# Key projections of six blocks made two blocks at a time with 512 moving columns, and the order of work around them

## What was changed

The keys of blocks 2 to 7 are projected for two blocks at once: a key unit then has 512 moving columns and fills a bank of PSUM. The values of both blocks of such a pair come first, then the keys of the pair. The last key unit of a pair tells after each input tile that it has been read (`ring_read`), and ScalarE writes this tile's high part of the next pair's first block there; the values wait for each tile of their block's low part. A block is loaded in two halves of the input tiles. The order of ScalarE's work in a block, the value unit after which `stats` is asked for, and the places of the gates' matmuls, of the first head's maxima, its turn and its spread are moved too.

```diff
 FIRST = AT["pool", 0]
-STATS_AFTER = {0: 3, BLOCKS - 2: 2}
+STATS_AFTER = {b: 3 for b in range(0, BLOCKS, 2)}
+KEY_GROUPS = [(0,), (1,)] + [(b, b + 1) for b in range(2, BLOCKS, 2)]
 STAGING = (0, 2, 3, 4, 5)
...
-FIRST_MAX = {0: {2: [0], 3: [1], 4: [2], 5: [3], 6: [4], 7: [5]}, 1: {1: [6], 2: [7], 3: [8], 4: [9], 5: [10], 6: [11]},
-             2: {1: [12], 3: [13], 4: [14], 5: [15], 6: [16]}}
-FIRST_TURN, FIRST_SPREAD = (3, 2), (3, 5)
+FIRST_MAX = {1: {6: [0], 7: [1]}, 2: {0: [2], 1: [3], 2: [4, 5], 3: [6], 4: [7], 5: [8, 9], 6: [10], 7: [11]},
+             3: {0: [12], 1: [13], 2: [14, 15], 3: [16]}}
+FIRST_TURN, FIRST_SPREAD, GATES_AT = (3, 4), (3, 6), (1, 2)
...
+        def group_cols(g):
+            first, last = xs(KEY_GROUPS[g][0]), xs(KEY_GROUPS[g][-1])
+            n = sum(xs(b)[1] for b in KEY_GROUPS[g])
+            return slice(first[0].start, last[0].stop), n, slice(first[2].start, last[2].stop)
...
-                if b:
-                    sp.wait_ge(xlo_done, KT * (b + 1))
-                    sp.wait_ge(sq_done, b + 1)
-                sp.dma_start(x_raw[:, :, 0:n], i_["x0"] if b == 0 else i_["xb"][b - 1]).then_inc(x_landed, 16)
+                for part, (k0, k1) in enumerate(OWN_PARTS):
+                    if b:
+                        sp.wait_ge(xlo_done, KT * b + k1)
+                        sp.wait_ge(sq_done, b + 1)
+                    sp.dma_start(x_raw[:, k0:k1, 0:n], i_["x0"][:, k0:k1, :] if b == 0 else i_["xb"][b - 1][:, k0:k1, :]) \
+                        .then_inc(x_landed[part], 16)
...
             def block_squares(b):
-                act.wait_ge(x_landed, 16 * (b + 1))
+                for part in range(2):
+                    act.wait_ge(x_landed[part], 16 * (b + 1))
                 squares(x_sq, x_raw, block_cols(b)[1], b + 1)
             def x_hi(b):
                 ring, n, _ = xs(b)
-                act.wait_ge(x_landed, 16 * (b + 1))
                 if b == 0:
                     act.wait_ge(stats_done, 1)
                     act.wait_ge(xlo_done, KT)
-                if b > 1:
+                if b in (2, 3):
                     act.wait_ge(proj_done, K_UNIT + PAIRS * (b - 1))
                     act.wait_ge(v_done, units_before(b - 1))
                 for k in range(KT):
+                    if k in (0, KT // 2):
+                        act.wait_ge(x_landed[k // (KT // 2)], 16 * (b + 1))
+                    if b >= 4:
+                        g = b // 2
+                        if k < KT - 1:
+                            act.wait_ge(ring_read, (KT - 1) * (g - 2) + k + 1)
+                        else:
+                            act.wait_ge(proj_done, K_UNIT + PAIRS * (g + 1))
                     nc.scalar.activation(xT.hi[:, k, ring], x_raw[:, k, 0:n], ACT.Copy, scale=const("g1", k)) \
...
             for b in range(BLOCKS - 1):
-                block_squares(b + 1)
-                x_hi(b + 1)
-                early = 2 if b in STATS_AFTER else 0
-                values_out(b, part=range(early))
-                root(rstd[:, xs(b + 1)[0]], b + 2)
-                values_out(b, part=range(early, 6))
+                factor_of_next = rstd[:, xs(b + 1)[0]]
+                if b % 2 == 0:
+                    x_hi(b + 1)
+                    block_squares(b + 1)
+                    values_out(b, part=range(2 if b == 0 else 3))
+                    root(factor_of_next, b + 2)
+                    values_out(b, part=range(2 if b == 0 else 3, 6))
+                elif b == 1:
+                    block_squares(b + 1)
+                    x_hi(b + 1)
+                    root(factor_of_next, b + 2)
+                    values_out(b)
+                else:
+                    block_squares(b + 1)
+                    values_out(b)
+                    x_hi(b + 1)
+                    root(factor_of_next, b + 2)
             values_out(BLOCKS - 1, query_hi)
...
-            def keys_out(b, m):
-                ring, n, pos = xs(b)
-                u = K_UNIT + PAIRS * b + m
-                dve.wait_ge(rstd_done, b + 2)
+            def keys_out(g, m):
+                ring, n, pos = group_cols(g)
+                u = K_UNIT + PAIRS * g + m
+                dve.wait_ge(rstd_done, KEY_GROUPS[g][-1] + 2)
                 dve.wait_ge(proj_done, u + 1)
...
                 token_factors(b + 1)
-            x_lo(BLOCKS - 1)
-            factors(BLOCKS - 1)
-            token_factors(BLOCKS - 1)
+            x_lo(3)
+            factors(3)
+            token_factors(3)
+            for g in range(2, len(KEY_GROUPS) - 1):
+                for m in range(PAIRS - 1):
+                    keys_out(g, m)
+                x_lo(2 * g)
+                keys_out(g, PAIRS - 1)
+                dve.wait_ge(proj_out, K_UNIT + PAIRS * (g + 1))
+                for b in (2 * g, 2 * g + 1):
+                    if b % 2:
+                        x_lo(b)
+                    factors(b)
+                    token_factors(b)
...
                     .then_inc(f_step, 1)
-            keys_out(BLOCKS - 2, 2)
+            keys_out(len(KEY_GROUPS) - 1, 0)
             dve.wait_ge(f_summed, 1)
...
             dve.wait_ge(gate_done, 6)
-            keys_out(BLOCKS - 2, 3)
-            for m in range(PAIRS):
+            for m in range(1, PAIRS):
                 for x in [x for after_k in FIRST_MAX.get(m, {}).values() for x in after_k]:
                     maxima(0, x)
                 if m == FIRST_TURN[0]:
                     tops(0)
                 if m == FIRST_SPREAD[0]:
                     shifts(0)
-                keys_out(BLOCKS - 1, m)
+                keys_out(len(KEY_GROUPS) - 1, m)
             for h in range(HEADS):
...
-            def project(ps, w, w0, moving, between=None):
+            def project(ps, w, w0, moving, between=None, read=None):
                 for k in range(KT):
                     mm = split_products(ps, w, w0, moving, [k], k == 0, k == KT - 1)
                     if k == KT - 1:
                         mm.then_inc(proj_done, 1)
+                    elif read:
+                        mm.then_inc(read, 1)
                     if between:
...
-            def keys(b, m, between=None):
-                c0, n, _ = block_cols(b)
-                u = K_UNIT + PAIRS * b + m
+            def keys(g, m, between=None):
+                ring, n, _ = group_cols(g)
+                u = K_UNIT + PAIRS * g + m
                 pe.wait_ge(proj_out, u - 1)
-                if b == 0:
+                if g == 0:
                     pe.wait_ge(*lo_sem(AT["k", m]))
                 if m == 0:
-                    pe.wait_ge(xlo_done, KT * (b + 2))
+                    pe.wait_ge(xlo_done, KT * (KEY_GROUPS[g][-1] + 2))
                 w, w0 = weights(AT["k", m])
-                project(proj_ps[u % 2][:, 0:n], w, w0, lambda p, k: xT.part(p)[:, k, c0:c0 + n], between)
+                read = ring_read if m == PAIRS - 1 and 2 <= g < len(KEY_GROUPS) - 1 else None
+                project(proj_ps[u % 2][:, 0:n], w, w0, lambda p, k: xT.part(p)[:, k, ring], between, read)
             def values(b):
-                if b >= BLOCKS - 2:
-                    pe.wait_ge(xlo_done, KT * (b + 2))
                 for v, (t, e) in enumerate(V_UNITS):
...
                     for k in range(KT):
+                        if b >= 2 and v == units_before(b):
+                            pe.wait_ge(xlo_done, KT * (b + 1) + k + 1)
                         for y, (a, c) in enumerate(PASSES):
...
                     stats(own_sq, UN, 0)
-            for b in range(BLOCKS - 2):
+            for b in range(2):
                 for m in range(PAIRS):
                     keys(b, m)
                 values(b)
-            values(BLOCKS - 2)
-            values(BLOCKS - 1)
-            def gates(k):
-                if k == 1:
-                    flat = fz[:, :, :].rearrange("p t h -> p (t h)")
-                    sums_before = ftot[:, 0:TILES - 1, :].rearrange("p t h -> p (t h)")
-                    pe.wait_ge(f_step, 12)
-                    nc.tensor.matmul(turn_ps[:, 0:TILES * HEADS], tri[:, :], flat, start=True, stop=True)
-                    nc.tensor.matmul(turn_ps[:, HEADS:TILES * HEADS], ones[:, :], sums_before, start=False,
-                                     stop=True, skip_group_check=True).then_inc(f_summed, 1)
+            for g in range(2, len(KEY_GROUPS)):
+                for b in KEY_GROUPS[g]:
+                    values(b)
+                if g < len(KEY_GROUPS) - 1:
+                    for m in range(PAIRS):
+                        keys(g, m)
+            def gates():
+                flat = fz[:, :, :].rearrange("p t h -> p (t h)")
+                sums_before = ftot[:, 0:TILES - 1, :].rearrange("p t h -> p (t h)")
+                pe.wait_ge(f_step, 12)
+                nc.tensor.matmul(turn_ps[:, 0:TILES * HEADS], tri[:, :], flat, start=True, stop=True)
+                nc.tensor.matmul(turn_ps[:, HEADS:TILES * HEADS], ones[:, :], sums_before, start=False,
```

(16 more changed lines are left out.)

## What the kernel has to compute

```python
h = jnp.concatenate([meta, x], axis=1)
z = rmsnorm(h, norm1_g) @ w_in
q, k, v = z[..., :512], z[..., 512:1024], z[..., 1024:1536]   # 8 heads of 64
f_logit = z[..., 1536:1544] + b_f
u = z[..., 1544:]
a = forgetting_attention(q, k, v, f_logit)
p = multiscale_pool(u, w_pool, pool_scale)
h = h + jnp.concatenate([a, p], axis=-1) @ w_out
up = causal_dwconv(rmsnorm(h, norm2_g) @ w_up, conv_w, conv_b)
h = h + (jax.nn.silu(up[..., :2688]) * up[..., 2688:]) @ w_down
y = rmsnorm(h, normf_g)[:, N_META:]
```

## Where the time went without the edit

| | before |
|---|---|
| time, median of 3 | 574.43 us (572.7 to 574.76) |
| the profiled execution's own time | 573.65 us |
| its span | 571.8 us |
| spans of the 8 cores | 569.1 to 571.8 us |
| granted TensorE clock, by core | 0.994 to 0.998 |
| TensorE (PE) busy | 545.1 us, 95% |
| VectorE (DVE) busy | 374.2 us, 65% |
| ScalarE (ACT) busy | 283.7 us, 50% |
| GpSimd (POOL) busy | 109.5 us, 19% |
| TensorE's share of the chain that ended last | 81% |

### Profiler output for the unedited kernel

One profiled execution on the slowest core, in us unless ns is written; L12 is line 12 of the kernel. 1 busy time (PEld: TensorE's weight loads), 2 busy tenths in 40 slices (PEclk: granted clock), 3 DMA queues, 4 the chain that ended last, 5 costly groups with the idle time before them and its releaser, 6 DMA issues.

```text
span 571.8 us, 10543 instructions; the slowest of 8 cores (569.1 to 571.8 us)
## 1 busy us (share of the span) xinstructions
PE 545.1 (95%) x4120; PEld 516.7 (90%) x4120; DVE 374.2 (65%) x700; ACT 283.7 (50%) x544; POOL 109.5 (19%) x84
## 2 busy tenths in 40 slices
PE   1989999999999999999999999998999999999995
PEld 1979999999999999988888888998999999999994
DVE  3888734324323634766666765679999988988973
ACT  6644543251341656167777668465455344344313
POOL 1030753330302312336454330000000000000000
PEclk9989999999999999999999999999999999999998
DMA  8945112102022001111221151656556665565501
GB/s 226 313 131 164 35 43 75 56 20 75 1 75 76 19 1 37 38 38 39 75 75 39 38 172 45 192 185 190 194 182 214 191 194 175 186 187 178 175 1 73
DMA packets 24016, 63.22 MB, mean 111 GB/s; under 512 B 1824, under 2 KB 11168, under 8 KB 23328
## 3 DMA queue, kind: packets, MB, share of 16 engines
q1 hardware_dynamic: 23968, 62.55, 35.9%
HBM read 57.27 MB, written 1.05 MB: 102 GB/s over the span
## 4 chain that ended last, share of the span: by engine, by line
PE 81%; DVE 8%; ACT 4%; DMA 4%; issue 2%; SPq 0%; DVEq 0%; ACTq 0%
PE bank L1247 35%; PE bank L1319 17%; PE bank L1531 10%; PE bank L1405 8%; PE bank L1347 3%; PE bank L1395 3%; PE bank L1396 2%; DMA x_raw<-in_x 2%; DMA own_raw<-in_x_own 2%; DVE slot_k_lo L876 1%; DVE xT_lo L890 1%; PE bank L1366 1%; DVE slot_v_lo L876 1%; ACT xg_hi L823 1%; DVE slot_own_lo L876 1%
## 5 line engine op out<-in xcount | busy, mean ns | idle before, releaser
L1319 PE MATMUL bank<-WV_hi,xT_hi 128*128 128x260 f32 x272 | 78.2, 288 | 0.0
L1319 PE MATMUL bank<-WV_hi,xT_lo 128*128 128x260 f32 x272 | 77.0, 283 | 0.0
L1319 PE MATMUL bank<-WV_lo,xT_hi 128*128 128x260 f32 x272 | 76.8, 282 | 0.0
L718 ACT ACTIVATE prob<-bank,gate 128x260 f32<-128x260 f32 (+3 forms) x136 | 55.3, 425 | 39.0 <-PE bank L1396 33.2
L1247 PE MATMUL bank<-xT_hi,WK_hi 128*128 128x256 f32 (+1 forms) x256 | 73.1, 286 | 0.1
L1247 PE MATMUL bank<-xT_lo,WK_hi 128*128 128x256 f32 (+1 forms) x256 | 72.3, 282 | 0.0
L1247 PE MATMUL bank<-xT_hi,WK_lo 128*128 128x256 f32 (+1 forms) x256 | 72.0, 281 | 0.0
L1405 PE MATMUL bank<-prob,V 128*65 128x260 f32 (+3 forms) x272 | 68.0, 333 | 0.0
L519 POOL TENSOR_TENSOR x_sq<-x_sq 128x1024 f32<-128x1024 f32 (+5 forms) x24 | 36.4, 1517 | 122.2 <-ACT x_sq L649 121.0
L1319 PEld LDWEIGHTS bank<-WV_hi,xT_hi 128*128 128x128 f32 x272 | 51.2, 188 | 0.2
L1319 PEld LDWEIGHTS bank<-WV_lo,xT_hi 128*128 128x128 f32 x272 | 51.2, 188 | 0.2
(11 more groups left out here) (206 smaller groups left out, 1536.3 us busy)
## 6 DMA issues: line engine op xcount, KB each, us to landing
raw_late<-in_w_gate SPq DMA_DIRECT2D x21, 512.0 KB, 3.4
raw_late<-in_w_value SPq DMA_DIRECT2D x21, 512.0 KB, 3.7
raw_late<-in_w_down SPq DMA_DIRECT2D x21, 512.0 KB, 3.5
x_raw<-in_xb SPq DMA_DIRECT2D x7, 1024.0 KB, 6.0
K<-K SPq DMA_DIRECT2D x8, 516.0 KB, 4.2
raw_late<-in_w_out SPq DMA_DIRECT2D x5, 512.0 KB, 6.6
raw_first<-in_w_v SPq DMA_DIRECT2D x3, 520.0 KB, 4.2
raw_first<-in_w_q SPq DMA_DIRECT2D x3, 512.0 KB, 11.0
```

The lines of the kernel that those rows point to most:

```text
L718: nc.scalar.activation(prob[s % PROBS][:, c0:QN], score_ps[s % 3][:, c0:QN], ACT.Exp, scale=SCALE, bias=gate[:, n, h:h + 1]).then_inc(exp_ ...
L1319: mm = nc.tensor.matmul(v_ps[v % 4][:, 0:VH], xT.part(a)[:, k, f0:f0 + P], WV.part(c)[:, w0:w0 + VH], start=k == 0 and y == 0, stop=k == K ...
```

## Measured

Run time went up by 3.0%.

The changed kernel takes 592.55 us (median of 5) against 574.43 us: 18.1 us longer, a ratio of 1.0305 with a 95% interval of 1.0282 to 1.0328. One of its five executions took 602.66 us with the cores of one die at a lower clock; the other four took 590.0 to 593.3 us, with a median of 592.0, and the ratio is theirs. The forecast of 584 us had the sign, not the size. The profiled execution took 590.0 us; its slowest core has a span of 588.0 us, 16.2 more than before.

What follows compares the result with a forecast made beforehand. The prediction took TensorE, paced by moving columns, to bound the projection stage. From 574.4 us, less 0.8 for wider matmuls, plus waits of 5.4, 3.6 and 1.5, it reached 584.1; it predicted 584 us, between 579 and 588.

Steps and rivals of the forecast that it cites:

- the wider matmul: Key projection of two joined blocks: about 0.003 us saved for each of 288 matmuls, 0.8 us in all.
- The 0.2345 us: Predicted start-to-start time of a 512-column key matmul, from 2.58 / 11, against 0.237 us for two of 256 columns.
- writing the ring behind the last key unit: Splitting x behind the last key unit itself was claimed to cost nothing.
- Which loop gets too tight: Loop around the one x_raw buffer: squares must be summed before each block's statistics matmul; TensorE waits, 5.4 + 3.6 us.
- blocks 4 and 6: Squares follow the previous block's root: sums take 8.4 us against 5.7 of value units, about 2.7 us waiting, twice (5.4).
- blocks 5 and 7: Late second half load: sums end near 18.8 us against 17.0 for TensorE, 1.8 us of waiting, twice (3.6).
- The forecast's way to 573.6 us: Half loads and earlier conversion put squares ahead of TensorE in every block, leaving only the 0.8 us; faster had chance 0.05.
- The gates: Prefix sums end 10.0 us after the last value unit, matmuls asked for at 7.7: about 1.5 us more waiting.
- 574.4 - 0.8 + 5.4 + 3.6 + 1.5: Time before, less wider matmuls, plus waits in blocks 4 and 6, in 5 and 7, and at the gates: 584.1 us.

## Looking back

### Why the prediction was right in its sign and wrong in its size

**The main cause of the 18.1 us** is that TensorE stands still in a stage where it had waited 0.9 us in all. The new order asks for the statistics of blocks 4 to 7 before the sums of their squares are ready, four waits of 10.1 us on the slowest core, and at the gates for 2.0 and 1.2 us more; after three of these six waits its clock ran at half, for 5.1 us of loss. With the sums on GpSimd cut to 0.95 us, which leaves out most of them, and all else of the change kept, the kernel took 579.46 us instead of 592.55. With the gates' matmuls four input tiles later, the first maxima later and GpSimd's split of the first head's keys behind the gates as well it took 575.83 us, against 574.13 us for the kernel before beside it.

**That the wider matmul gains almost nothing** was right. The forecast said 0.8 us in all; 96 matmuls of 512 columns took 22.30 us, and 192 of 256 took 22.80 in the kernel before and 22.68 in the changed kernel with each key matmul split in two, so 0.4 to 0.5 us for each pair of blocks, 1.2 to 1.5 in all. The 0.2345 us that the forecast took from the MLP's matmuls was 0.232 here. Time goes with the columns, and the 288 weight loads that were saved bought no more than this. Splitting all 512-column matmuls in two left the time as it was (591.18 us).

**That writing the ring behind the last key unit costs nothing** was right: the values start 0.24 us after the start of that unit's last matmul, the usual distance.

**Which loop gets too tight** was right, its terms less so. For blocks 4 and 6, whose squares wait for the root of the block before, 2.7 us of waiting were forecast each, and 2.12 and 1.38 measured. Block 6's is short because TensorE came late itself: it ran at half clock in the two value units ahead. The one core that did not, waited 2.14 us there; the other seven 0.6 to 1.4. For blocks 5 and 7, where the load decides, 1.8 us were forecast, and 3.67 and 2.96 measured. The mis-sized term there is the load: its second half was to land 10.5 us after the last key unit began, and landed 12.7 and 12.1 us after, 5.9 and 5.2 us from issue. In the row below ScalarE waits 2.49 us for the second half of block 5 (timeline of ScalarE, slowest core of the changed kernel). The four together were forecast as 9.0 us and measured as 10.1, close by luck: 5.4 came out as 3.5 and 3.6 as 6.6. The forecast's way to 573.6 us, half loads that put the squares ahead of TensorE in every block, did not come: each of the eight cores had all four waits.

```profile
149.03 1.71 ACT L692 ACTIVATE xT_hi<-x_raw,small 128x256 fp32r<-128x256 f32 x4 [0.28 <-DMA x_raw<-in_xb]
153.23 1.72 ACT L692 ACTIVATE xT_hi<-x_raw,small 128x256 fp32r<-128x256 f32 x4 [2.49 <-DMA x_raw<-in_xb]
154.85 1.90 ACT L658 ACTIVATE x_sq<-x_raw 128x2048 f32<-128x2048 f32 x1
```

**The gates** were forecast to wait 1.5 us more than before; the wait for the prefix sums was 2.0 us where it had been 0.4, so this term was right (the forecast's own figures, 10.0 - 7.7 less the 0.4 of before, give 1.9; the sums ended 9.8 us after the last value unit and were asked for at 7.8). Not foreseen was what came next: on two of the eight cores, the slowest one among them, the division of the gates on VectorE took 4.4 to 4.5 us in place of 0.23, and TensorE waited 1.2 us for it. Rows of it stand in the last section.

**The step that failed** is the sum itself, which priced a wait at its own length: 574.4 - 0.8 + 5.4 + 3.6 + 1.5 has no term for the clock behind a wait. On the slowest core three stretches of half clock made the waits 5.1 us dearer, and on the mean of the eight cores 4.9. Smaller misses add to it: the waits for the loads of blocks 5 and 7 (3.6 forecast, 6.6 measured, partly made up for by the other two) and the 1.2 us for the gates' division. Filling five of the waits with useless matmuls left the sums as late as they were, kept the mean clock at 0.994 or more on every core of the profiled execution and brought the kernel from 592.55 to 586.0 us. These some 6 us show that the clock costs, but are not its exact price: the wait for the gates' division went with them on the two cores that had it, and some of the time that the clock gave back went into longer waits. The Trainium skill, in "TensorE: Matmul & The Clock Gate", section "What's actually happening", states that activity is what releases the throttle and that the two levels are 1.2 and 2.4 GHz. The trace agrees: 260 columns in 0.217 us behind a wait are 1.2 GHz, and the distance was 0.12 us otherwise, a little more than half.

The account on the slowest core: 10.1 for the sums, 3.2 - 0.4 at the gates, 5.1 for the clock, less some 1.3 for the wider matmuls, is 16.7 us; the span grew by 588.0 - 571.8 = 16.2. These are the slowest cores of two executions, and not the same core. In the mean of the eight cores it is 8.4 + 1.9 + 4.9 - 1.3 = 13.9 of a growth of 586.2 - 570.7 = 15.5 us; the last 1.6 us lie outside these terms. Of the cores each had its own set of slow stretches, and the time is that of the slowest one: spans were 581.9 to 588.0 us where they had been 569.1 to 571.8. The profiled execution was the fastest of the changed kernel; in the median one the slowest core had 590.6 us.

### What to carry to other kernels

Before joining matmuls to make them wider, read the start-to-start distance at both widths: where it goes with the columns, there is nothing to win, and the order that the joining forces is all that is bought. A reordering on an engine with no idle time is priced by the slack of each result that it asks for: the time from when it is ready to when it is wanted, and not the idle time of the engine that makes it. Here the sums of a block had been ready 9.9 us early, and in the new order TensorE waited for them. Waits of some 2 us and more on TensorE should be priced with a possible stretch at half clock behind each (here 1.7 us a stretch), in the range as well as in the sum. If a wait cannot be avoided, harmless matmuls in it can be a gain. Asking for the statistics later in the same order of keys and values, which would keep the sums, was not tried.

### What the runs showed of the hardware

**A stopped TensorE comes back slow, but not after each stop of the same length.** On one core waits of 2.12, 3.67 and 2.03 us were followed by half clock, and waits of 1.38 and 2.96 us were not; other cores had other sets. Counted over the eight cores of the changed kernel from 96 to 264 us, 23 of the 31 waits of 1.9 us or more were followed by a stretch that lost 1.7 us, and none of the 11 from 0.6 to 1.85 us. Why one of 2.96 us escaped was not tried.

**GpSimd can hold up VectorE until its own instruction ends.** Timeline of the changed kernel, slowest core:

```profile
237.10 4.60 POOL L600 TENSOR_TENSOR K<-K 64x2064 fp32r<-64x2064 f32 x1 [7.23 <-ACT K L728]
237.37 4.42 DVE L1137 TENSOR_SCALAR gate<-gate 128x136 f32<-128x136 f32 x1
```

and of the kernel with the waits filled, where VectorE was first by 0.13 us:

```profile
234.43 0.23 DVE L1137 TENSOR_SCALAR gate<-gate 128x136 f32<-128x136 f32 x1
234.56 4.65 POOL L600 TENSOR_TENSOR K<-K 64x2064 fp32r<-64x2064 f32 x1 [7.24 <-ACT K L728]
```

The same VectorE instruction takes 0.23 or 4.42 us by who comes first, and in the second case ends with GpSimd's (241.79 and 241.70 us). The Trainium skill, in "SBUF — State Buffer", section "SBUF: two separate sides", calls the pair of ports that both engines use an exclusive lock, held for the whole instruction; the trace agrees where GpSimd starts first. Where VectorE does, it only shows that VectorE is not held up, for its 0.23 us are too short to tell whether GpSimd waited.

**Half a load is not half the time.** A 1,024 KB load of a block took 6.0 us from issue to landing (median of 7, before), a 512 KB half 5.4 us (median of 14, after; 3.7 to 5.9 us for the four halves of blocks 5 and 7), the second issued before the first had landed. Why a half gains so little was not tried.
